# Inference step on 8 cores: x 0's weight slot moved ahead of ada 2 with first-half products moved up, and the state update moved ahead of out 2

### Which function is being tuned?

```python
sh1, sc1, ga1, sh2, sc2, ga2 = split(silu(c) @ w_ada + b_ada, 6)      # each 1024 wide
h = rmsnorm(x, g_mix) * (1 + sc1) + sh1
q, k, v, z, xbc, dt_raw = split(h @ w_in)
...                                                                    # attention, conv, state-space scan
x = x + ga1 * (mix @ w_out)
h2 = rmsnorm(x, g_ffn) * (1 + sc2) + sh2
u = relu(h2 @ w_up)
x = x + ga2 * ((u * u) @ w_down)
return rmsnorm(x, g_final), k, v, conv_state, h_T                      # h_T: the updated state
```

### What was edited?

At the start x 0's slot is streamed after ada 5 and ahead of ada 2. The first-half products of dt (feature tiles 0 to 3) are issued after ada 2 and 3 and ahead of their turning; those of x 0 stand around the last turning, and those of x 1 behind it. ScalarE splits x 0 ahead of all tiles of h; VectorE multiplies all eight tiles by the norm before the first modulation. The gather of cached pages waits for the third high half instead of the first. Near the end the state update's products go ahead of out 2, the low split of up 0 goes ahead of the adding of out 2, the second half of the turned rows of h2 goes to bank 7 instead of bank 0, and up 0 waits for half 0 of the split rows only (up 1 for both). Some semaphores are merged.

```diff
-EARLY = (0, 1, 4, 5, 2, 3, 6, 7)
+EARLY = [("ada", 0), ("ada", 1), ("ada", 4), ("ada", 5), ("x", 0), ("ada", 2), ("ada", 3), ("ada", 6), ("ada", 7)]
...
 MIDDLE = [
-    ("dta", 0), ("xa", 0), ("xa", 1), ("dt", 0), ("x", 0), ("x", 1), ...
+    ("dt", 0), ("x", 0), ("x", 1), ...
 LOADED = [
-    ("x", 0), ("ada", 8), ("ada", 9), ("own", "q"), ...
+    ("ada", 8), ("ada", 9), ("own", "q"), ...
...
 # gpsimd, ahead of the gather of pages
-            pool.wait_ge(S("w_high"), 1)
+            pool.wait_ge(S("w_high"), 3)
...
 # tensor
-            for n, c in enumerate((0, 2, 1, 3)):
+            def ada_pair(n, c):
                 if n:
                     pe.wait_ge(S("part_sb"), n)
                 ada(2 * c, False)
                 ada(2 * c + 1, False)
+            def part_turned(n, c):
                 pe.wait_ge(S("part_sb"), n + 1)
                 for t in range(4):
                     ins = mm(bk[6][:, (4 * c + t) * 2:(4 * c + t + 1) * 2], part[:, t * P:(t + 1) * P],
                              cst[:, K_KS2:K_KS2 + 2], start=True, stop=True)
                 ins.then_inc(S("mod_ps"), 1)
+            ada_pair(0, 0)
+            part_turned(0, 0)
+            ada_pair(1, 2)
+            part_turned(1, 2)
+            ada_pair(2, 1)
...
+            dt_tile(range(0, KT // 2))
+            part_turned(2, 1)
+            ada_pair(3, 3)
+            feat_tile(("x", 0), half_parts(pe, FIRST["x", 0], 0), 0, P, range(0, KT // 4))
+            part_turned(3, 3)
+            feat_tile(("x", 0), half_parts(pe, FIRST["x", 0], 0), 0, P, range(KT // 4, KT // 2))
+            feat_tile(("x", 1), half_parts(pe, FIRST["x", 0], 1), 0, P, range(0, KT // 2))
...
-            pe.wait_ge(S("m_low"), 2)
-            for k in (2, 3):
-                out_tile(k)
+            pe.wait_ge(S("mod_sb"), 6)
             for k, (r0, m) in enumerate(((0, OWNP), (OWNP, DT))):
                 for g in range(GR):
                     cols = slice(g * 256, (g + 1) * 256)
                     ins = mm(bk[2 + k][:, cols], btk[r0:r0 + m, 4, g * NS:(g + 1) * NS], xwo[r0:r0 + m, cols],
                              start=True, stop=True)
             ins.then_inc(S("add_ps"), 1)
+            pe.wait_ge(S("m_low"), 2)
+            for k in (2, 3):
+                out_tile(k)
...
-                turn_rows(bk[(6, 0)[half]], half)
-            pe.wait_ge(S("m_low"), 4)
+                turn_rows(bk[6 + half], half)
...
             for k in range(16):
                 g, s = k // 2, FIRST["up", k]
+                if k < 2:
+                    pe.wait_ge(S("m_low"), 3 + k)
...
 # scalar
+            split_high(act, WIDE[0])
             for f in range(KT):
-                if f == KT // 2:
-                    split_high(act, WIDE[0])
...
 # vector; before, modulation(half) held the copies and the multiplications by rs
+            copy_part(0, 0)
+            v.wait_ge(S("rstd"), 1)
+            for f in range(4):
+                normed(f)
+            copy_part(2, 1)
+            for f in range(4, 8):
+                normed(f)
+            modulation(0)
+            h_part(0)
+            for f in range(1, 4):
+                h_part(f)
+                h_rest(f - 1)
+            h_rest(3)
+            copy_part(1, 2)
+            low_half(v, 0, 0)
+            copy_part(3, 3)
+            low_half(v, 0, 1)
+            modulation(1)
+            h_part(4)
+            for f in range(5, 8):
+                h_part(f)
+                h_rest(f - 1)
+            h_rest(7)
...
                 if kind == "out" and k >= 2:
                     half = k - 2
                     cols = slice(half * TP, (half + 1) * TP)
+                    if half == 0:
+                        split_low(v, FIRST["up", 0])
                     used(v, FIRST[item])
                     v.wait_ge(S("xown_loaded"), 16)
                     add_rows(bk[OUT_BANKS[half]], half * TP, TP, 0).then_inc(S("x_new"), 1)
...
                         v.tensor_scalar(small[0:OWN, M_HS + 1:M_HS + 2], small[0:OWN, M_HS:M_HS + 1], 1.0 / D, EPS, ALU.mult, ALU.add)\
                             .then_inc(S("half_mean"), 1)
-                        split_low(v, FIRST["up", 0])
```

More of the change, by code:

```diff
@@ L72 @@
 MIDDLE = [
-    ("dta", 0), ("xa", 0), ("xa", 1), ("dt", 0), ("x", 0), ("x", 1), ("ada", 8), ("ada", 9), ("own", "q"), ("turn_q", 0), ("mod", 4), ("ada", 10),
+    ("dt", 0), ("x", 0), ("x", 1), ("ada", 8), ("ada", 9), ("own", "q"), ("turn_q", 0), ("mod", 4), ("ada", 10),
     ("ada", 11), ("x", 2), ("mod", 5), ("K", 0), ("x", 3), ("ada", 12), ("ada", 13), ("turn_t", 0), ("K", 1), ("x", 4), ("K", 2), ("mod", 6),
@@ L142 @@
 LOADED = [
-    ("x", 0), ("ada", 8), ("ada", 9), ("own", "q"), ("ada", 10), ("x", 2), ("ada", 11), ("ada", 12), ("ada", 13), ("x", 4), ("ada", 14), ("ada", 15),
+    ("ada", 8), ("ada", 9), ("own", "q"), ("ada", 10), ("x", 2), ("ada", 11), ("ada", 12), ("ada", 13), ("x", 4), ("ada", 14), ("ada", 15),
     ("own", "C"), ("own", "z"), ("k", 0), ("k", 2), ("v", 0), ("v", 2), ("out", 0), ("out", 1), ("out", 2), ("ada", 16), ("ada", 17), ("out", 3),
@@ L146 @@
 ] + TAIL[10:]
-for item_ in [("ada", j) for j in EARLY] + LOADED:
+for item_ in EARLY + LOADED:
     FIRST[item_] = len(STREAM)
@@ L167 @@
 SPARE = SLOTS + 3
-ORDER = [("ada", j) for j in EARLY] + MIDDLE + [("out", i[1]) if i[0] == "out_s" else i for i in MIXERS] + TAIL[2:]
+ORDER = [i for i in EARLY if i[0] == "ada"] + MIDDLE + [("out", i[1]) if i[0] == "out_s" else i for i in MIXERS] + TAIL[2:]
 def last_item(n):
@@ L512, in _ @@
             sp.wait_ge(S("y_stored"), 32)
-            sp.wait_ge(S("ssm_stored"), 16 * 2)
-            sp.wait_ge(S("conv_stored"), 16)
+            sp.wait_ge(S("state_stored"), 16 * 3)
         @block.gpsimd
@@ L519, in _ @@
             pool.dma_start(ptab[:, :], bass.AP(ptr.tensor, ptr.offset, [[0, P], [1, PAGES]])).then_inc(S("ptab_loaded"), 16)
-            pool.memset(qcur[:, :, :], 0.0).then_inc(S("qcur_zero"), 1)
-            pool.memset(nearb[:, :], 0.0).then_inc(S("nearb_zero"), 1)
+            pool.memset(qcur[:, :, :], 0.0).then_inc(S("pool_zero"), 1)
+            pool.memset(nearb[:, :], 0.0).then_inc(S("pool_zero"), 1)
             pool.wait_ge(S("table_ready"), 1)
@@ L525, in _ @@
             pool.wait_ge(S("table_stored"), 16)
-            pool.wait_ge(S("nearb_zero"), 1)
+            pool.wait_ge(S("pool_zero"), 2)
             pool.wait_ge(S("idx_ready"), 1)
-            pool.wait_ge(S("w_high"), 1)
+            pool.wait_ge(S("w_high"), 3)
             for g in range(2 * GROUPS):
@@ L552, in _ @@
             pool.wait_ge(S("state_ready"), 2)
-            pool.dma_start(o["ssm_p"], state).then_inc(S("ssm_stored"), 16)
-            pool.dma_start(o["ssm_s"], h0T[:, :]).then_inc(S("ssm_stored"), 16)
+            pool.dma_start(o["ssm_p"], state).then_inc(S("state_stored"), 16)
+            pool.dma_start(o["ssm_s"], h0T[:, :]).then_inc(S("state_stored"), 16)
             pool.wait_ge(S("gc_ready"), CT)
-            pool.dma_start(o["conv"], gc[:, :, :]).then_inc(S("conv_stored"), 16)
+            pool.dma_start(o["conv"], gc[:, :, :]).then_inc(S("state_stored"), 16)
         @block.tensor
@@ L682, in out_tile @@
                            range(4 * half, 4 * half + 4), half == 1, half == 0).then_inc(used_sem[PLACE[FIRST["out", k]]], 1)
+            pe.wait_ge(S("wdt_low"), 1)
+            pe.wait_ge(S("table_ready"), 1)
+            pe.wait_ge(S("lam_exp"), 1)
+            dt_tile(range(0, KT // 2))
[5 more added lines that the diff above has]
+            feat_tile(("x", 1), half_parts(pe, FIRST["x", 0], 1), 0, P, range(0, KT // 2))
             for item in MIDDLE + MIXERS:
@@ L698, in _ @@
                     feat_tile(item, half_parts(pe, FIRST[item], n % 2), 0, P, range(0, KT // 2))
-                elif kind == "xa":
-                    feat_tile(("x", n), half_parts(pe, FIRST["x", n], n % 2), 0, P, range(0, KT // 2))
                 elif kind in ("x", "k", "vb"):
@@ L714, in _ @@
                     dt_tile(range(KT // 2, KT)).then_inc(S("dt_ps"), 1)
[L715 to L720, removed]
                 elif kind == "ada":
@@ L1174, in _ @@
                         for i in range(2):
-                            rows_high(3 + i, bk[(6, 0)[i]], i)
+                            rows_high(3 + i, bk[6 + i], i)
                         for s in next_slots(item):
@@ L1248, in copy_part, with normed @@
                 v.tensor_copy(part[:, :], bk[4][:, :]).then_inc(S("part_sb"), 1)
+            def normed(f):
+                v.tensor_tensor(xT[:, f, :], xT[:, f, :], rs, ALU.mult).then_inc(S("xn"), 1)
             def modulation(half):
[L1252 to L1258, removed]
+                fs = slice(4 * half, 4 * half + 4)
                 v.wait_ge(S("xn"), 4 * half + 4)
@@ L1263, in modulation @@
                                       bc(par[:, PC_BADA + t0:PC_BADA + t0 + 4].unsqueeze(2), [P, 4, 2]), ALU.add))
-                fs = slice(4 * half, 4 * half + 4)
```

(15 more changed lines are left out.)

### What does the profiler show before the change?

One profiled execution on the slowest core, in us unless ns is written; L12 is line 12 of the kernel. 1 busy time (PEld: TensorE's weight loads), 2 busy tenths in 40 slices (PEclk: granted clock), 3 DMA queues, 4 the chain that ended last, 5 costly groups with the idle time before them and its releaser, 6 DMA issues.

```text
span 358.5 us, 6848 instructions; the slowest of 8 cores (350.4 to 358.5 us)
## 1 busy us (share of the span) xinstructions
PE 320.6 (89%) x2478; PEld 231.2 (64%) x2478; DVE 221.0 (62%) x340; ACT 179.4 (50%) x254; POOL 78.5 (22%) x86
## 2 busy tenths in 40 slices
PE   2776699989899999997989898989899999999992
PEld 0543379758588598876778564755466566657991
DVE  2133683785878688012535462658799697698862
ACT  1512252562475655126526241644667889685731
POOL 1000079002244462540563444000010000000000
PEclk9995559999899999998999999999899999999998
DMA  7999999999998998672566899797999999999901
GB/s 164 320 318 346 335 298 334 274 342 327 334 324 274 299 312 293 188 188 97 137 219 202 234 321 278 266 344 248 306 326 339 320 332 340 335 325 342 366 6 33
DMA packets 18580, 98.45 MB, mean 275 GB/s; under 512 B 3735, under 2 KB 3996, under 8 KB 9076
## 3 DMA queue, kind: packets, MB, share of 16 engines
q1 hardware_dynamic: 12708, 79.98, 69.0%
q0 software_dynamic: 5840, 18.04, 16.7%
HBM read 96.87 MB, written 1.14 MB: 273 GB/s over the span
## 4 chain that ended last, share of the span: by engine, by line
PE 67%; DMA 11%; DVE 6%; another core or an unknown queue 5%; issue 4%; ACT 4%; SPq 1%; DVEq 0%; ACTq 0%
PE bank L644 32%; DMA ring<-in_weights 11%; PE bank L625 9%; PE bank L626 9%; PE bank L570 4%; PE bank L786 2%; PE bank L604 2%; PE bank L666 2%; ACT arena L965 1%; PE bank L636 1%; PE bank L637 1%; ACT high_r L373 1%; PE bank L827 1%; PE bank L836 1%
## 5 line engine op out<-in xcount | busy, mean ns | idle before, releaser
L625 PE MATMUL bank<-arena_r,high_r 128*128 128x260 f32 x224 | 62.2, 298 | 1.6 <-DVE ring_r L377 1.6
L626 PE MATMUL bank<-arena_r,high_r 128*128 128x260 f32 x224 | 59.8, 288 | 0.0
L539 POOL DMA_INDIRECT pages<-in_pages_k,idx x32 | 36.4, 1137 | 91.7 <-PE bank L786 48.8
L644 PE MATMUL bank<-ring_r,arena_r 128*72 128x512 f32 (+2 forms) x148 | 52.7, 356 | 0.0
L644 PE MATMUL bank<-high_r,arena_r 128*72 128x512 f32 (+2 forms) x184 | 50.0, 360 | 0.0
L965 ACT ACTIVATE arena<-bank 128x512 f32<-128x512 f32 (+7 forms) x55 | 24.3, 483 | 51.1 <-remote 13.8
L625 PEld LDWEIGHTS bank<-arena_r,high_r 128*128 128x128 f32 x224 | 43.5, 194 | 9.7 <-issue 9.5
L626 PEld LDWEIGHTS bank<-arena_r,high_r 128*128 128x128 f32 x224 | 43.4, 194 | 0.5 <-issue 0.5
L539 POOL DMA_INDIRECT pages<-in_pages_v,idx x32 | 32.6, 1020 | 43.8 <-PE bank L666 32.6
L965 ACT ACTIVATE arena<-arena 128x523 f32<-128x523 f32 (+6 forms) x41 | 23.5, 590 | 35.0 <-DVE arena L1552 14.3
L644 PE MATMUL bank<-pages_r,arena_r 128*72 128x512 f32 (+1 forms) x136 | 36.2, 354 | 1.3 <-DVE arena_r L1298 1.3
(11 more groups left out here) (263 smaller groups left out, 558.4 us busy)
## 6 DMA issues: line engine op xcount, KB each, us to landing
ring<-in_weights SPq DMA_DIRECT2D x56, 1024.0 KB
arena<-in_weights SPq DMA_DIRECT2D x13, 1024.0 KB, 12.4
vtk<-in_weights SPq DMA_DIRECT2D x3, 1024.0 KB
arena<-in_x_feat SPq DMA_DIRECT2D x2, 1040.0 KB, 9.5
arena<-in_gains SPq DMA_DIRECT2D x2, 288.0 KB
pages<-in_pages_k,idx POOLq DMA_INDIRECT x32
pages<-in_pages_v,idx POOLq DMA_INDIRECT x32
near<-bias_table POOLq DMA_DIRECT2D x2, 192.0 KB, 12.9
```

Source lines behind the costliest of these rows:

```text
L539: pool.indirect_dma_start(pages[:, g % 2, q * TP:(q + 1) * TP], None, src, bass.IndirectOffsetOnAxis(idx[:, page:page + 1], 0)).then_inc(l ...
L625: mm(b0[0:m, 0:HF], w_[:, f, c0:c0 + m], x[:, f, 0:HF], start=st, stop=en)
L626: ins = mm(b1[0:m, 0:HF], w_[:, f, c0:c0 + m], x[:, f, HF:T], start=st, stop=en)
L644: ins = mm(out, x_[:, f, m0:m0 + m], w_[:, j, :], start=start and j == 0 and k == 0, stop=stop and j == len(fs) - 1 and k == 2)
```

### How long did it take before?

| | before |
|---|---|
| time, median of 3 runs | 359.53 us (357.78 to 364.64) |
| the profiled execution's own time | 360.02 us |
| its span, slowest core (core 1) | 358.5 us; cores 350.4 to 358.5 |
| PE busy | 320.6 us, 89% |
| DVE / ACT busy | 221.0 us / 179.4 us |
| DMA | 98.45 MB, mean 275 GB/s |
| chain that ended last | PE 67%, DMA 11%, DVE 6% |

### What did the forecast say?

TensorE, hardly stopping from about 53 to 352 us, was taken as the bound. Gains of 2 us at the start, 1.9 at the end and 0.6 for the clock sum to 4.5, 3.5 kept: 356.0 us, between 352.0 and 360.0.

### Did it help?

Change in run time: +4.4%.

| | before | after |
|---|---|---|
| time, median of 6 runs | 358.68 us (357.09 to 364.64) | 374.94 us (374.39 to 377.47) |
| ratio after to before | | 1.044, 95% interval 1.0365 to 1.0514 |
| the profiled execution's own time | 360.02 us | 374.76 us |
| its span, slowest core | 358.5 us (core 1) | 373.2 us (core 4) |
| PE busy | 320.6 us, 89% | 337.2 us, 90% |

What follows compares the result with a forecast made beforehand.

Steps and rivals of the forecast that it cites:

- TensorE hardly stops: From about 53 to 352 us: only how soon work arrives at the start and the halt before up 0 count.
- The start was forecast to gain 2 us: Start of kernel: two covered copies (3.0 us) less one for later modulation and longer wait for ada 2; 1.5 to 3 us.
- the two copies: Start: turnings wait 1.95 and 1.04 us for copies; the moved dt and x 0 products were to cover these.
- kept 3.5 of 4.5 us: Summed gain cut because DMA is saturated between 55 and 120 us and may hold back a TensorE that comes earlier.
- The end was forecast to gain 1.9 us: Near the end: out 3's adding begins 1.2 us earlier, and up 0 with half the rows needs about 0.7 us less.
- 0.6 for the clock: Up 0's first products: a shorter halt may keep the clock up, 1.5 us at even odds or less.
- The strongest way to the slower side: Ada 2, 3, 6, 7 a slot later, low clock, ring slots freed 5 us later: start loses 5, end gains 1.9; 363 us.

### Why was the prediction wrong: a wait moved by two halves?

The main cause of the slowdown is the start of the gather of cached pages, together with the products moved forward. The change made the gather wait for the third high half instead of the first, so that on core 1 it started at 58.4 us instead of 45.5 us. The third group of key pages was issued at 85.6 us, sooner than before, but its queue was still busy with the first two groups and the small tables behind them. It was there at 109 us. TensorE came to it at 101.5 us and halted for 7.6 us (4.4 to 9.4 us on the eight cores). With that one wait moved back to about 47 us, and all else of the change kept, the kernel took 357.9 us, where the changed kernel on the same chip took 374.5 us and the kernel before 359.6 us. The wait alone isn't enough: put into the kernel before, it cost 0.9% (362.0 us), with waits of 3.5 us at most. Without the moved products the ring slots came free later, and the gather's queue moved 1.3 to 2.2 MB from 60 to 70 us instead of 0.9 to 1.2 MB.

The loss has two parts. On a chip where no core of the changed kernel fell to the lower clock, it took 365.8 us, 1.013 of the kernel before (1.003 to 1.023); against the 0.995 that the early gather gave on two other chips this is 1.8%, 6.5 us, about the length of the halt. On the chip where both were run together, the one run of the changed kernel without the lower clock took 363.4 us, 5.5 us above the 357.9 us with the early gather, so that about 11 of the 16.6 us between the two kernels are the lower clock. In the profile of the changed kernel this was 0.81 granted from 117 to 276 us on cores 4 and 5, some 8 us behind the restart, and nearly as long on cores 6 and 7. On that one chip six of seven runs of the changed kernel had the lower clock, against one of twelve with the early gather and none of 17 of the kernel before; with one wait as the only difference, the late gather brings it there. That it must follow a halt isn't so, as on another chip it did so in none of four runs of the changed kernel (halts of 4.8 to 11.3 us in the profiled one), and in one of four of the kernel before with its gather started near 66 us (halts of 11.5 to 14.5 us; 375.0 us, 1.035 of the kernel before). It also came in runs without a halt, as in three of seven of the kernel before there. What brings it on stays open. The Trainium skill, "TensorE: Matmul & The Clock Gate", section "Seeing it yourself", tells of a peak-current limiter that takes a whole die to 13/16 of the clock once three of its cores run dense matmuls. By that the level agrees (0.81). The extent doesn't, and the measurement decides: in one run cores 2 and 3 had it and cores 0 and 1 of the same die not, and in the kernel before, with TensorE busy for 89% of the span, all eight cores had mean clocks of 0.939 to 0.963.

Step by step:

- "From about 53 us to 352 us TensorE hardly stops, so what counts is how soon it gets its work at the start and how long it halts before up 0." It held for the kernel before and was taken for a property of the changed one too, which halted for 4.4 to 9.4 us near 105 us. The gather of pages is fed by another queue with a start of its own, and the prediction has no term for it, although the moved wait is part of the change. This is the step that failed.
- The start was forecast to gain 2 us. On core 1 TensorE's last product of dt came 4.65 us sooner, the two copies were covered, and the clock rose at 42 us instead of 52 us. The size was short, by the clock. But it didn't last. With the early gather core 1's lead was 4.6 us at 56 us, none at the first group of key pages (85.9 us against 85.5), 1.9 us at the third (103.3 against 105.2) and 0.3 us at 240 us. The forecast had kept 3.5 of 4.5 us, as DMA is saturated there, and in the end nearly everything was taken back. That DMA took it isn't shown for the first loss: between 55 and 59 us TensorE stood for 2.9 us in three waits whose releaser the profile doesn't show, and from 58 to 65 us the granted clock was 0.56.
- The end was forecast to gain 1.9 us, and 0.6 for the clock. With the changes near the end alone, the stretch from the turned rows of mix to the first turned rows of u was 3.4 us shorter in the trace, as up 0 did start at full clock. The time didn't follow: its ratio was 1.0008 (0.9962 to 1.0054). The last weights land at 340 us with or without these changes, where 1.2 of the 3.4 us was waited for again. The rest is open.
- The strongest way to the slower side was said to be late ada weights and a low clock in the start, 363 us. The weights of ada 2 and 3 did come 2.7 and 2.2 us later, but the moved products filled the time, and the clock was high from 42 us on. With the gather started at 31.9 us something like that way did come: ada 6 and 7 were turned 6.5 us later than in the changed kernel, and it took 363.2 us.

There remain the 50 us between the gather's start and the third group. The Trainium skill, "DMA: Bandwidth & Descriptors", section "Queues, rings and completion order", says that each DMA engine takes turns between the queues that have work, a packet at a time. The trace agrees, as far as the sums of all 16 engines can show it: from 60 to 110 us core 1 of the changed kernel moved 1575 packets of the queue with the gather and 1529 of the weights' queue. The gather's queue had the smaller packets, and so 4.36 of 15.57 MB, 87 of 311 GB/s.

### What carries over to other kernels?

A semaphore count is a time: when the events behind it move, the wait moves with it, so work out for every waiter of a moved event when it now starts, above all for a slow queue that must be ahead of TensorE by tens of microseconds. A transfer waits for what is ahead of it in its queue, and here tables of small rows took as many packets as pages with twice their bytes. A lead gained ahead of a stretch with the DMA at full share may be lent, not given: ask which transfer lands last, and whether it comes sooner. Where one halt lets all cores restart together, look at the clock of each core for a long way behind it, and time the kernel on more than one chip.

### What the hardware did that was not expected

- A granted clock of 0.81, between the two levels, for up to 159 us, often on pairs of cores and not on a whole die: cores 2 to 5 in one execution, 4 and 5 alone in another, all eight in three. On one chip it cost about 11 us of 375, judged by the one run of the changed kernel without it.
- The same kernel against the same kernel before was 1.044 on one chip and 1.013 on another.
- TensorE got the third group of key pages 46.8 to 52.0 us behind the gather's start, on all cores of two different kernels with starts near 66 and 58 us, though this group was issued only 22 to 39 us ahead.
- The queue with the gather and the weights' queue moved nearly equal numbers of packets, 1575 and 1529 in 50 us, although their bytes differed (4.36 and 11.15 MB). In 15 us the gather's queue moved 1.52 MB with pages alone, and 0.74 MB with the small tables.
